# An S5 recurrence interleaved with an input projection: pieces moved to earlier tiles, and half products begun three tiles sooner

**Profiler page.** One profiled execution on the slowest core, in us unless ns is written; L12 is line 12 of the kernel. 1 busy time (PEld: TensorE's weight loads), 2 busy tenths in 40 slices (PEclk: granted clock), 3 DMA queues, 4 the chain that ended last, 5 costly groups with the idle time before them and its releaser, 6 DMA issues.

```text
span 1614.6 us, 34641 instructions
## 1 busy us (share of the span) xinstructions
PE 1564.3 (97%) x14790; PEld 1420.8 (88%) x14790; DVE 1133.2 (70%) x1750; ACT 673.6 (42%) x1170; POOL 218.6 (14%) x198
## 2 busy tenths in 40 slices
PE   8999999999999998999999999999999999999996
PEld 6676678999898996599986689999999999999995
DVE  8947577652377758646533698986788678877889
ACT  3452654421344433312344454635463446344632
POOL 2020122334133321523000210000000000000000
PEclk9999999999999999999999999999999999999998
DMA  5110011112333216401051103030303030302003
GB/s 183 40 41 27 26 41 38 40 41 63 61 58 73 47 32 244 154 14 53 27 228 60 53 1 105 1 105 1 105 1 105 2 105 1 98 9 91 15 1 108
DMA packets 53288, 100.77 MB, mean 62 GB/s; under 512 B 7856, under 2 KB 34848, under 8 KB 52880
## 3 DMA queue, kind: packets, MB, share of 16 engines
q1 hardware_dynamic: 52032, 96.25, 19.0%
q0 software_dynamic: 1104, 2.32, 0.5%
HBM read 90.38 MB, written 7.58 MB: 61 GB/s over the span
## 4 chain that ended last, share of the span: by engine, by line
PE 56%; DVE 4%; ACT 1%; issue 1%; DVEq 0%; ACTq 0%
PE ps L2250 13%; PE ps L2252 13%; PE ps L2251 13%; PE ps L2084 4%; PE ps L2092 3%; PE ps L2090 3%; PE ps L2091 3%; PE ps L2164 1%; PE ps L2055 1%; PE ps L2125 1%; DVE regA L2921 1%; PE ps L2064 1%; DVE froot L2915 0%; DVE acc L2598 0%; PE ps L2152 0%
## 5 line engine op out<-in xcount | busy, mean ns | idle before, releaser
L2250 PE MATMUL ps<-v_hi,o_hi 128*128 128x264 f32 x1792 | 510.7, 285 | 3.1 <-issue 3.1
L2251 PE MATMUL ps<-v_lo,o_hi 128*128 128x264 f32 x1792 | 508.9, 284 | 0.0
L2252 PE MATMUL ps<-v_hi,o_lo 128*128 128x264 f32 x1792 | 508.7, 284 | 0.0
L2250 PEld LDWEIGHTS ps<-v_hi,o_hi 128*128 128x128 f32 x1792 | 336.8, 188 | 3.6 <-issue 3.3
L2252 PEld LDWEIGHTS ps<-v_hi,o_lo 128*128 128x128 f32 x1792 | 337.4, 188 | 0.0
L2251 PEld LDWEIGHTS ps<-v_lo,o_hi 128*128 128x128 f32 x1792 | 337.1, 188 | 0.3
L480 PE MATMUL ps<-regH,regW 128*128 128x352 f32 x432 | 131.8, 461 | 0.0
L472 PE MATMUL ps<-regA_ra,more_ra 128*128 128x352 f32 x384 | 126.9, 330 | 0.2 <-DVE regH_ra L1020 0.2
L474 PE MATMUL ps<-regA_ra,regW_ra 128*128 128x352 f32 x384 | 123.3, 321 | 0.0
L473 PE MATMUL ps<-regH_ra,more_ra 128*128 128x352 f32 x384 | 123.2, 321 | 0.0
L480 PEld LDWEIGHTS ps<-regH,regW 128*128 128x128 f32 x432 | 80.9, 190 | 43.7 <-issue 0.8
(11 more groups left out here) (507 smaller groups left out, 3138.7 us busy)
## 6 DMA issues: line engine op xcount, KB each, us to landing
raw<-w_ff_in SPq DMA_DIRECT2D x32, 512.0 KB, 3.7
regW<-w_in_in SPq DMA_DIRECT2D x27, 512.0 KB, 3.5
regW<-w_ff_in SPq DMA_DIRECT2D x24, 512.0 KB, 4.4
regA<-xT_in SPq DMA_DIRECT2D x6, 1408.0 KB, 16.2
regA<-scr SPq DMA_DIRECT2D x48, 96.0 KB, 3.6
feat<-cv_in SPq DMA_DIRECT2D x8, 512.0 KB, 14.6
regH<-ck_in SPq DMA_DIRECT2D x8, 512.0 KB, 8.4
ext<-w_ff_in SPq DMA_DIRECT2D x8, 512.0 KB, 4.8
```

The costliest lines, as they stand in the source:

```text
L2250: pe.matmul(bank, hi, x_hi, start=begins, stop=False, skip_group_check=over)
L2251: pe.matmul(bank, hi, x_lo, start=False, stop=False, skip_group_check=over)
L2252: ins = pe.matmul(bank, lo, x_hi, start=False, stop=(k == 3), skip_group_check=over)
```

**Old kernel.**

| what | value |
|---|---|
| median of three runs | 1615.31 us |
| profiled execution, its time | 1616.42 us |
| profiled execution, its span | 1614.6 us |
| granted TensorE clock, mean | 0.99 |
| TensorE busy | 1564.3 us (97%) |
| VectorE busy | 1133.2 us (70%) |
| ScalarE busy | 673.6 us (42%) |
| GpSimd busy | 218.6 us (14%) |

**Computes.**

```python
h = rmsnorm(x, p['norm_mix'])
z = h @ p['w_in']
(d_q, d_k, d_v, d_beta, d_alpha, d_gate,
 l_q, l_k, l_v, l_i, l_f, l_o, s_u) = jnp.split(z, _split_points(), axis=-1)
qkv, new_conv = causal_conv_silu(jnp.concatenate([d_q, d_k, d_v], axis=-1), conv_buf, p['dn_conv_w'])
q = _l2norm(cq.reshape(b, L, DN_HEADS, DN_DK))      # k alike
...
ys, new_re, new_im = s5_ssm(s_u, ssm_re, ssm_im, ...)   # complex diagonal scan over time
zg = jax.nn.gelu(ys)
s5_out = zg * jax.nn.sigmoid(zg @ p['s5_w_glu'] + p['s5_b_glu'])
```

**Patch.** Six things change. The products of halves begin at tile 8 instead of 11, with `HI` and `LO` three tiles earlier. The S5 pieces and the gate rows R0 to R3 get other places in the plan, most of them earlier, and `u1`, `u2` now stand ahead of `bt`; R4 and R5 stay close to their place. `U1` lies in other memory (the first two tiles of `qkv`), so that `u1` waits for the last of h. The first block of x comes in two transfers, each with its semaphore, and the constants come behind the second weight tile. VectorE adds the first block's squares ahead of the powers (`grow(Lp, ...)`). GpSimd applies the gain to the second weight tile ahead of five of its transfers.

```diff
-        U1 = regA[:, 0:2048].rearrange("p (g i n) -> p g i n", g=16, i=LC)
+        U1 = qkv[:, 0:2, :].rearrange("p n t -> p (n t)")[:, 0:2048].rearrange("p (g i n) -> p g i n", g=16, i=LC)
...
-        FIRST_SPLIT = 11
+        FIRST_SPLIT = 8
...
-        fills = [("bt", k) for k in range(4)] + [("u1", k) for k in range(4)] + [("u1s", k) for k in range(2)] + \
-                [("u2", k) for k in range(4)] + [("u2s", 0), ("kf", 0), ("kf", 1)] + \
+        fills = [("u1", k) for k in range(4)] + [("u1s", k) for k in range(2)] + [("u2", k) for k in range(4)] + \
+                [("bt", k) for k in range(4)] + [("u2s", 0), ("kf", 0), ("kf", 1)] + \
...
-        after = {(3, 0): [("R", 0)], (3, 1): [("bt", 0), ("bt", 1)], (3, 2): [("bt", 2), ("bt", 3), ("u1", 0)],
-                 (4, 0): [("u1", 1), ("u1", 2), ("u1", 3), ("R", 1)], (4, 1): [("u1s", 0), ("u1s", 1), ("u2", 0)], (4, 2): [("u2", 1), ("u2", 2), ("u2", 3)],
-                 (5, 0): [("u2s", 0), ("kf", 0), ("kf", 1), ("R", 2)], (5, 1): [("S", 0, 0), ("S", 0, 1)], (5, 2): [("S", 1, 0), ("S", 1, 1)],
-                 (6, 0): [("S", 2, 0), ("S", 2, 1), ("R", 3)],
-                 (7, 0): [("Y", 0, 0), ("Y", 0, 1), ("R", 4)], (7, 1): [("Y", 1, 0), ("Y", 1, 1)], (7, 2): [("Y", 2, 0), ("Y", 2, 1)],
-                 (8, 0): [("y1", 0), ("y1", 1)], (8, 1): [("y1", 2), ("y1", 3)], (8, 2): [("y1s", 0), ("y1s", 1)],
-                 (9, 0): [("yo", 0), ("yo", 1), ("R", 5)], (9, 1): [("yo", 2)], (9, 2): [("yo", 3), ("yos", 0)],
+        after = {(2, 1): [("u1", 0), ("u1", 1)], (2, 2): [("u1", 2), ("u1", 3), ("u1s", 0)],
+                 (3, 0): [("u1s", 1), ("u2", 0), ("u2", 1)], (3, 1): [("u2", 2), ("u2", 3), ("bt", 0)],
+                 (3, 2): [("bt", 1), ("bt", 2), ("bt", 3)],
+                 (4, 0): [("u2s", 0), ("kf", 0), ("kf", 1), ("R", 0)], (4, 1): [("S", 0, 0), ("S", 0, 1), ("R", 1)], (4, 2): [("S", 1, 0), ("S", 1, 1)],
+                 (5, 0): [("S", 2, 0), ("S", 2, 1), ("R", 2)], (5, 1): [("Y", 0, 0), ("Y", 0, 1)],
+                 (5, 2): [("Y", 1, 0), ("Y", 1, 1), ("Y", 2, 0), ("Y", 2, 1)],
+                 (6, 0): [("y1", 0), ("y1", 1), ("y1", 2), ("R", 3)], (6, 1): [("y1", 3), ("y1s", 0), ("y1s", 1)],
+                 (6, 2): [("yo", 0), ("yo", 1)], (7, 0): [("yo", 2)],
+                 (7, 1): [("yo", 3), ("yos", 0)], (8, 0): [("R", 4)], (9, 0): [("R", 5)],
                  (13, 0): [("gl", 0), ("gl", 1)], (14, 0): [("gl", 2), ("gl", 3)],
...
-        for b, at_ in enumerate(((9, 1), (9, 2), (10, 0))):
+        for b, at_ in enumerate(((FIRST_SPLIT - 2, 1), (FIRST_SPLIT - 2, 2), (FIRST_SPLIT - 1, 0))):
             then(*at_, "HI", b)
-            then(10, b, "LO", b)
+            then(FIRST_SPLIT - 1, b, "LO", b)
             if b:
                 then(10, b, "LD", 1, 2 * b - 2, b + 1)
...
-                x_block(0)
+                for h, name in enumerate(("x0", "x0b")):
+                    ks = slice(4 * h, 4 * h + 4)
+                    sp_.dma_start(xv[:, ks, blk(0)], t["xT"][:, ks, blk(0)]).then_inc(sem(name), 16)
+                sp_.dma_start(ring[1], t["w_in"][1]).then_inc(sem("w1"), 16)
                 sp_.dma_start(cst[:, :], t["cst"][:, 0:384]).then_inc(sem("cst_in"), 16)
-                sp_.dma_start(ring[1], t["w_in"][1]).then_inc(sem("w1"), 16)
                 x_block(1)
+                sp_.wait_ge(sem("x0b"), 16)
                 x_block(2)
...
                 def u1(q):
+                    act.wait_ge(sem("h_ready"), NB * KT)
...
                 def y1s(q):
+                    act.wait_ge(sem("hend_ready"), 1 + len(ROUND))
...
-                quarter = [acc[:, k * 264:(k + 1) * 264] for k in range(4)]
-                grow(Lp, LC, quarter)
-
...
                 square_sum(0)
+                quarter = [acc[:, k * 264:(k + 1) * 264] for k in range(4)]
+                grow(Lp, LC, quarter)
```

More of the change, by code:

```diff
@@ L243, in build @@
         DT, LRD, TH, MAG, SIN, COS, KR, CR, CI, X1, X2, X3, X4, INV, MAG8, Z1, Z2 = range(17)
-        for n in ("par_in cst_in x0 x1 x2 w_gain raw_evac sq_sum table sq_ready ss_ps root_ready h_ready w0 w1 w2 gemm evac dve_step act_step "
+        for n in ("par_in cst_in x0 x0b x1 x2 w_gain raw_evac sq_sum table sq_ready ss_ps root_ready h_ready w0 w1 w2 gemm evac dve_step act_step "
                   "bc_in h0_in us_zero toep_zero toep_in angle trig bl cl tables fp fa fv xs ext_ready conv_ready "
@@ L413, in _ @@
                 pool.dma_start(above, t["cst"][:, CC["above"]:CC["above"] + 6 * CW].rearrange("p (l m) -> p l m", l=6)).then_inc(sem("h0_in"), 16)
+                with_gain(1)
                 pool.dma_start(h0[:, :, :, :], t["h0"]).then_inc(sem("h0_in"), 16)
@@ L419, in _ @@
                 pool.dma_start(craw, t["s5_c"]).then_inc(sem("bc_in"), 16)
-                with_gain(1)
                 pool.wait_ge(sem("toep_zero"), 1)
@@ L459, in B_ @@
                         for k in range(KT):
+                            if (n, b, k) == (0, 0, 4):
+                                pe.wait_ge(sem("x0b"), 16)
                             if n == 1 and k == 4:
@@ L636, in squares @@
                     for k in range(k0, k1):
+                        if (b, k) == (0, 4):
+                            act.wait_ge(sem("x0b"), 16)
                         act.activation(hv[:, k, blk(b)], xv[:, k, blk(b)], ACT.Square).then_inc(sem("sq_ready"), 1)
```

**Predicted.** The prediction took TensorE to bound the projection stage, hardly idle between 41 and 413 us. Its terms, -8.5 + 4 + 8 - 2.9 - 0.3, came to about 0, hence 1615.5 us, with a range of 1607 to 1621 us.

**After the run.** Change in run time: +0.98%.

The change made the kernel slower by about 1%: 1633.02 us (median of four runs, 1630.59 to 1633.90) against 1614.68 us before, a ratio of 1.0098 with a 95% interval of 1.0078 to 1.0118. The profiled execution spans 1632.0 us, 17.4 us more than the one before.

The account below looks back on a forecast made before the run.

Parts of the forecast that it names:

- Nine blocks of halves in place of plain ones: Tiles 8, 9 and 10: a block falls from 4.8 us or a little less to 3.8, giving about 8.5 us.
- R1 between the S5 rounds: VectorE's gate step before the second S5 round: TensorE reaches the last S product about 4 us too early, adding 4 us.
- R4 ahead of the convolution: Around tile 8 on VectorE: 8 us of the 10.3 us gate step become a wait for the norm sums after tile 9.
- One of the three old waits at the norm sums goes: The next convolution starts sooner relative to TensorE, so one existing wait, up to 2.9 us, disappears.
- The opening: TensorE's 1.8 us wait for the sums of squares disappears, but first root and second block's sums come no sooner: 0.3 us gained.
- The prediction's one rival: VectorE keeps up as moved steps fill its earlier idle time; both new waits nearly vanish: 1606 us; faster by over 0.3%: 0.24.

**Why the prediction of no change was wrong.**

The forecast was 1615.5 us, with 1607 to 1621 as its range. It measured 1633.02 us. The main cause is that VectorE works the gate step R4 behind the first block of tile 8, ahead of the second convolution, so that TensorE waits 16.5 us before the norm sums of q and k that need this convolution. With R4 alone moved back behind tile 6's first block, the wait was 2.1 us and the ratio to the kernel before 0.9991 (0.9969 to 1.0013) instead of 1.0098 (1.0078 to 1.0118): this takes back all of the slowdown.

Step by step, with the terms of the sum:

- *Nine blocks of halves in place of plain ones, -8.5 us.* Right, nearly to the size. Products of halves start every 0.159 us, which makes 3.82 us a block against 4.73, and 8.2 us for nine.
- *R1 between the S5 rounds, +4 us.* Right: the wait of the last S5 state product is 4.4 us. The block behind it took 6.03 us, about 1 us more than its neighbours' 5.00. With R1 done ahead of the first round (and R4 moved back as well) the wait was gone.
- *R4 ahead of the convolution, +8 us.* The mechanism was right and the size wrong: this is the step that failed. The prediction took 8 of R4's 10.3 us as a wait and left VectorE the rest as slack. There was no slack: with R4 moved back, TensorE still waited 2.1 us at this norm sum, so R4's place made 14.3 of the 16.5 us. And R4 itself took 16.5 us there, not 10.3 (that this equals the wait is chance). Its two-input instructions ran beside GpSimd's splitting of weight tiles: L1111 took 3.17 us against 1.25, L1119 1.87 against 0.17, L1122 3.31 against 1.21. With the halves begun at tile 11, GpSimd idle beside R4 and R4 in the same place, R4 took 10.3 us and the wait was 1.6 us; but there VectorE also had no low halves to make, and TensorE came to the norm sum 5.6 us later. So of the 14.9 us between the two waits 6.2 are R4's stretching and 5.6 TensorE's earlier arrival; the rest, about 3, is what else VectorE had to do there. The prediction priced R4 from a trace in which nothing ran on GpSimd at that time. The same trace shows the stretching elsewhere, on a convolution without and with GpSimd's work beside it (4.10 and 7.64 us):

```profile
138.28 4.10 DVE L1010 SCALAR_TENSOR_TENSOR acc<-ext,par,acc 128x1080 f32<-128x1080 f32 x3
...
225.66 7.64 DVE L1010 SCALAR_TENSOR_TENSOR acc<-ext,par,acc 128x1080 f32<-128x1080 f32 x3
...
225.97 2.79 POOL L435 TENSOR_TENSOR more_ra<-regW,cst 128x1024 fp32r<-128x1024 f32 x1 [21.19 <-PE ps L474]
228.84 3.32 POOL L437 TENSOR_TENSOR regW_ra<-regW,more_ra 128x1024 fp32r<-128x1024 f32 x1
```

- *One of the three old waits at the norm sums goes, -2.9 us.* Nearly right: beside the long one these waits fell from 5.5 to 1.8 us (18.3 less 16.5). The one of 2.2 us went, and the one of 2.9 became 1.5.
- *The opening, -0.3 us.* The sum was right, the step half right. TensorE's wait for the sums of squares does not disappear; it is 1.8 us as before and has moved from the first block's sums to the second's, because the powers now follow on VectorE. The first product of tile 2 starts at 41.33 us instead of 41.72.
- *Not in the sum: the clock.* After the long wait TensorE ran 4.7 us at half clock (granted 0.50), an estimated 2.3 us lost. The small S5 products `kf`, ahead of both waits, took 5.35 us at a granted clock of 0.67; before, and with R4 alone moved, they took 3.68 at 1.00. R4's place does not explain it: `kf` runs before R4 in each of these kernels, and took 5.35 us again with R1 moved as well. Why the clock fell there stays open.

Together, -8.2 for the blocks, +4.4 and +1.0 for R1, +16.5 for the wait behind R4 and +2.3 for the clock after it, -3.7 for the old waits, -0.4 for the opening, +1.7 for `kf` and -1.8 for three small waits that no longer occur, this gives +11.8 us. The next stage begins at 432.00 us instead of 420.29, 11.7 later. The remaining 5.7 us of the profiled difference lie in stages that the change doesn't touch. The one behind, a chain of small products, took 205.8 us against 201.5, which is 4.3 of the 5.7; with R4 moved it took 203.1 and with the halves at tile 11 200.2, from the same instructions, with half-clock stretches of different length near its end. Why they differ stays open.

On the stretching, the Trainium skill says ("SBUF — State Buffer", section "Who interferes with whom") that a VectorE instruction with two SBUF inputs contends with a GpSimd instruction that reads SBUF. The Trainium skill adds (same page, section "SBUF: two separate sides") that whichever of the two starts first holds the other off for the whole instruction. The trace agrees: the GpSimd instruction that began at 189.91 ends at 194.27, and L1111, begun at 192.21, ends 1.11 us behind it, about the time that it takes alone.

The prediction's one rival was a faster kernel, 1606 us, should VectorE keep up. That was the wrong side to guard: of the two waits one came in full and the other at twice its size.

**What to carry to other kernels.**

Where engines follow one plan, moving TensorE's pieces forward and leaving a side step (here a gate step of 10 us on VectorE) where it was changes what that step stands in front of. Go through each engine's own order behind the move: what is idle earlier, and what now queues behind what. Price a moved instruction by what runs beside it at its new place, not by its duration at the old one. A step that is stretched in idle time costs nothing; the same step ahead of what TensorE waits for cost 14.3 us. A change with a sound gain of 8 us can be kept: with R4 moved into VectorE's idle time and R1 ahead of the first S5 round the same change was faster than before by 0.5%.

**What the runs showed of the hardware.**

- A VectorE instruction of 6 x 32 elements took 1.87 us instead of 0.17 beside a GpSimd instruction over 128 x 1024 elements. GpSimd was held up as well: its split at 189.91, begun while a VectorE scan ran, took 4.36 us, and the one at 201.13 2.34.
- After 16.5 us without a product, TensorE's granted clock was 0.50, and it was 1.00 again 4.7 us after work resumed. After the 4.4 us wait of the state products the mean granted clock from 112 to 117 us was 0.77; with R1 moved there was no wait, and it was 1.00.
- After shorter waits it went either way. In the kernel before, whose waits in these stages are up to 2.9 us, the clock was 1.00 from 41 to 560 us, and with R4 alone moved it was 1.00 after a wait of 2.1 us. With R1 moved as well it was 0.64 from 196 to 200 us, after an equal wait, and with the halves begun at tile 11 it was 0.57 from 244 to 248 us, after one of 2.2 us.
- The clock also fell without a wait, in the small S5 products `kf`: 0.67, and 5.35 us, in the change; 1.00, and 3.68 us for the same instructions, with R4 moved. Each figure is from one profiled execution.
